# Seven half products per pair of blocks for gate and up of the first feed-forward, with modulation rows between VectorE's weighings

**Profile.** One profiled execution on the slowest core, in us unless ns is written; L12 is line 12 of the kernel. 1 busy time (PEld: TensorE's weight loads), 2 busy tenths in 40 slices (PEclk: granted clock), 3 DMA queues, 4 the chain that ended last, 5 costly groups with the idle time before them and its releaser, 6 DMA issues.

```text
span 2209.9 us, 20051 instructions
## 1 busy us (share of the span) xinstructions
PE 1976.1 (89%) x7886; PEld 1127.9 (51%) x7886; DVE 621.7 (28%) x1149; ACT 291.6 (13%) x659; POOL 85.2 (4%) x123
## 2 busy tenths in 40 slices
PE   8999999899999999998999999999999876555664
PEld 5444464344444443644688888887888421111111
DVE  6881483354450301003521102125222300000001
ACT  2200280100000000203410000014001200000000
POOL 1110000010002300000000000000000000000000
PEclk9999999999999999999999999999999987888877
DMA  9771202255557211312144543442363699999997
GB/s 350 263 251 48 76 1 79 86 190 168 170 173 204 91 66 50 105 48 77 42 150 150 176 140 128 155 139 93 119 226 132 262 414 422 422 422 422 422 421 297
DMA packets 86005, 422.50 MB, mean 191 GB/s; under 512 B 9841, under 2 KB 9969, under 8 KB 60913
## 3 DMA queue, kind: packets, MB, share of 16 engines
q1 hardware_dynamic: 70416, 364.10, 44.2%
q0 software_dynamic: 15520, 57.45, 8.0%
HBM read 420.47 MB, written 2.95 MB: 192 GB/s over the span
## 4 chain that ended last, share of the span: by engine, by line
PE 76%; DMA 17%; DVE 5%; issue 1%; ACT 1%; SPq 0%; DVEq 0%; ACTq 0%
PE ps L604 55%; DMA hT<-in_up 6%; PE ps L662 5%; DMA hT<-in_down 5%; DMA hT<-in_gate 4%; PE ps L1000 4%; PE ps L720 2%; PE ps L753 2%; PE ps L777 2%; DVE small L1554 1%; PE ps L766 1%; DVE aux L1453 1%; PE ps L679 1%; DMA aux<-in_ada 1%; PE ps L711 1%
## 5 line engine op out<-in xcount | busy, mean ns | idle before, releaser
L604 PE MATMUL ps<-xn,ring 128*128 128x256 f32 (+1 forms) x2432 | 768.5, 478 | 7.0 <-ACT xn L1112 5.7
L604 PEld LDWEIGHTS ps<-xn,ring 128*128 128x128 f32 x2432 | 463.0, 191 | 308.7 <-issue 267.6
L604 PE MATMUL ps<-big,ring 128*128 128x256 f32 (+1 forms) x1088 | 314.6, 452 | 11.3 <-DMA ring<-in_memkv 9.8
L604 PEld LDWEIGHTS ps<-big,ring 128*128 128x128 f32 x1088 | 208.6, 192 | 116.0 <-issue 84.5
L1000 PE MATMUL ps<-ring,aux 128*32 128x512 f32 x768 | 157.8, 746 | 83.2 <-DMA ring<-in_up 29.3
L604 PE MATMUL ps<-aux,ring 128*128 128x257 f32 x704 | 153.4, 381 | 0.0
L604 PEld LDWEIGHTS ps<-aux,ring 128*128 128x128 f32 x704 | 133.8, 190 | 18.9 <-issue 0.4
L1453 DVE SCALAR_TENSOR_TENSOR aux<-aux,scond 128x1024 f32<-128x1024 f32 x112 | 137.4, 1280 | 8.1 <-DMA aux<-in_ada 8.1
L1778 DVE TENSOR_TENSOR work<-work,ps 128x512 f32<-128x512 f32 x8 | 8.3, 1041 | 420.2 <-PE ps L1000 420.2
L1000 PEld LDWEIGHTS ps<-ring,aux 128*32 128x32 f32 x768 | 32.6, 122 | 172.1 <-issue 172.1
L1000 PE MATMUL ps<-ring,work 128*32 128x512 f32 x336 | 76.0, 795 | 41.9 <-DMA ring<-in_down 25.3
(11 more groups left out here) (215 smaller groups left out, 1279.2 us busy)
## 6 DMA issues: line engine op xcount, KB each, us to landing
ring<-in_gate SPq DMA_DIRECT2D x48, 1024.0 KB, 15.1
ring<-in_up SPq DMA_DIRECT2D x48, 1024.0 KB, 15.3
ring<-in_gu SPq DMA_DIRECT2D x88, 512.0 KB, 3.5
ring<-in_down SPq DMA_DIRECT2D x42, 1024.0 KB, 15.5
aux<-in_ada POOLq DMA_DIRECT2D x64, 512.0 KB, 4.4
ring<-in_wqkv SPq DMA_DIRECT2D x48, 512.0 KB, 3.6
ring<-in_down SPq DMA_DIRECT2D x32, 704.0 KB, 4.0
ring<-in_win SPq DMA_DIRECT2D x44, 512.0 KB, 3.5
```

The costliest lines, as they stand in the source:

```text
L604: mm = pe.matmul(ps[:, bank(s, c), 0:T], ring[:, slot(s.u0, j), k * P:(k + 1) * P], rhs(kk), start=kk == 0, stop=kk == nk - 1)
```

**Old kernel.**

| what | value |
|---|---|
| median of three runs | 2214.83 us |
| profiled execution, its own time | 2211.71 us |
| its span | 2209.9 us |
| mean granted TensorE clock | 0.957 of full speed |
| PE busy | 1976.1 us (89%) |
| DVE busy | 621.7 us (28%) |
| ACT busy | 291.6 us (13%) |
| chain that ended last | PE 76%, DMA 17%, DVE 5%, ACT 1% |
| L604 within that chain | 55% |

**Computes.**

```python
def swiglu(h, w_gate_up, w_down):
    gu = h @ w_gate_up
    g, u = jnp.split(gu, 2, axis=-1)
    return (jax.nn.silu(g) * u) @ w_down

def first_block(...):
    h, hc = x, ctx
    for i in range(DEPTH):                       # DEPTH = 2
        sh_m, sc_m, g_m, sh_f, sc_f, g_f = (t[:, None, :] for t in adaln(c, ada_w[i], ada_b[i]))
        csh_m, csc_m, cg_m, csh_f, csc_f, cg_f = adaln(c_ctx, ada_w[i], ada_b[i])
        ...                                      # attention; h = h + g_m * y, hc likewise
        h = h + g_f * swiglu(modulate(rmsnorm(h, norm_ffn[i]), sh_f, sc_f), ffn_w_gate_up[i], ffn_w_down[i])
        if not last:
            hc = hc + cg_f * swiglu(modulate(rmsnorm(hc, norm_ffn[i]), csh_f, csc_f),
                                    ffn_w_gate_up[i], ffn_w_down[i])
```

**Change tried.** In `gu0` the gate unit G and the up unit U of a pair, each cut into the first and second half of the input features, and the tokens, cut into context and latent and into the same halves of features, form a 2 x 2 by 2 x 2 block product. Eight half products are replaced by seven (each four matmuls of 256 columns). VectorE forms sums of the token blocks once (`sum_tokens`) and three sums and one difference of weight blocks per pair (`sum_weights`), and puts the products together (`pair_products`); ScalarE copies the first product out of PSUM before the second is added, and takes silu in two halves of 256 columns (`pair_silus`). One group of 16 modulation units moves from `gu0` to the stages before the first attention, and the other two stand one unit at a time at two places in a pair; the mask and bias loads of the second attention on the GpSimd queue wait until `gu0` has ended. Cut to its core:

```diff
-MOD_FIRST, MOD_EARLY = 16, 48
+MOD_FIRST, MOD_EARLY = 16, 64
...
         sq = work[:, 0:KC * TOK].rearrange("p (k t) -> p k t", k=KC)
         mod_ring = [aux[:, 4096:5120], aux[:, 5120:6144], big[:, 11264:12288]]
-        mod_sums = [aux[:, 2048:4096].rearrange("p (c n) -> p c n", c=2),
-                    aux[:, 6144:8192].rearrange("p (c n) -> p c n", c=2)]
+
+        def mod_sums(group, part):
+
+            at = aux[:, 6144:8192] if part else (work if group else aux)[:, 2048:4096]
+            return at.rearrange("p (c n) -> p c n", c=2)
+
+        third_sum = work[:, 4096:4352]
+        token_sums = [aux[:, 0:1024], aux[:, 1024:2048], None, work[:, 0:1024]]
+        token_sums = [v if v is None else v.rearrange("p (k t) -> p k t", k=4) for v in token_sums]
+        token_sums[2] = xn[:, 0:4, lat]
+        weight_sums = [(aux[:, 2048:2560], aux[:, 2560:3072], aux[:, 3072:3584]),
+                       (aux[:, 3584:4096], work[:, 1024:1536], work[:, 1536:2048])]
...
+            pool.wait_ge(s_used, st["down0"].u0)
 
 
 
...
 
+            def seven(s, ready, between):
+
+
+                T1, T2, T3, T4 = token_sums
+
+                def product(m, dst, weights, tokens, first=True, last=True):
+                    for k in range(4):
+                        mm = pe.matmul(dst, weights[:, k * P:(k + 1) * P], tokens(k), start=first and k == 0,
+                                       stop=last and k == 3)
+                    return mm
+
+                def parts(m):
+                    b = 3 * (m % 2)
+                    gate, up = ring[:, slot(s.u0, 2 * m), 0:UNIT], ring[:, slot(s.u0, 2 * m + 1), 0:UNIT]
+                    return gate, up, ps[:, b, 0:LAT], ps[:, b + 1, 0:LAT], ps[:, b + 1, LAT:TOK], ps[:, b + 2, 0:LAT], \
+                        ps[:, b + 2, LAT:TOK]
+
+                def first(m):
+                    gate, up, p1, p6, p7, p4, p5 = parts(m)
+                    landed(s.u0, 0, 2 * m)
+                    if m >= 2:
+                        pe.wait_ge(s_freeA, s.a0 + m - 1)
+                    for k in range(4):
+                        if m == 0:
+                            pe.wait_ge(ready[0], ready[1] + k)
+                        mm = pe.matmul(p1, gate[:, k * P:(k + 1) * P], xn[:, k, 0:CTX], start=k == 0, stop=False,
+                                       skip_group_check=True)
+                    mm.then_inc(s_p1, 1)
+
+                def second(m):
+                    gate, up, p1, p6, p7, p4, p5 = parts(m)
+                    pe.wait_ge(s_p1sb, m + 1)
+                    for k in range(4, KC):
+                        if m == 0:
+                            pe.wait_ge(ready[0], ready[1] + k)
+                        mm = pe.matmul(p1, gate[:, k * P:(k + 1) * P], xn[:, k, 0:CTX], start=False, stop=k == KC - 1,
+                                       skip_group_check=True)
+                    mm.then_inc(s_p2, 1)
+
+                def others(m):
+                    gate, up, p1, p6, p7, p4, p5 = parts(m)
+                    S1, S2, S4 = weight_sums[m % 2]
+                    landed(s.u0, 0, 2 * m + 1)
+                    if m == 0:
+                        pe.wait_ge(s_tsum, 1)
+                    pe.wait_ge(s_wsum, m + 1)
+                    product(m, p6, S2, lambda k: T2[:, k, :])
+                    product(m, p7, up[:, 0:512], lambda k: T3[:, k, :]).then_inc(s_pq, 1)
+                    if m >= 2:
+                        pe.wait_ge(s_late, m - 1)
+                    product(m, p4, up[:, 512:UNIT], lambda k: T4[:, k, :])
+                    for k in range(4):
+                        mm = pe.matmul(p5, S1[:, k * P:(k + 1) * P], T1[:, k, :], start=False, stop=False,
+                                       skip_group_check=True)
+                    mm.then_inc(s_pq, 1)
+
+                def last(m):
+                    gate, up, p1, p6, p7, p4, p5 = parts(m)
+                    S1, S2, S4 = weight_sums[m % 2]
+                    pe.wait_ge(s_up, m + 1)
+                    for k in range(4):
+                        mm = pe.matmul(p5, S4[:, k * P:(k + 1) * P], xn[:, 4 + k, lat], start=False, stop=k == 3,
+                                       skip_group_check=True)
+                    mm.then_inc(s_used, 2)
+
+                first(0)
+                first(1)
+                second(0)
+                second(1)
+                for m in range(FC):
+                    if m >= 2:
+                        first(m)
+                    others(m)
+                    if m >= 2:
+                        second(m)
+                    last(m)
+                    between(m)
+
             def mod_rows(n):
 
 
...
                     pe.wait_ge(s_freeA, st["k0"].a1)
-                    pe.wait_ge(s_mod, 3)
+                    pe.wait_ge(s_mod, 1)
+                mod_steps({2: 3}, {3: 3})(c)
                 rotate(c, [qk[:, 2 * c, lat], qk[:, 2 * c + 1, lat]], const("rot_a"))
 
             tokens(st["v0"], lambda k, q: xn[:, k, q * P:(q + 1) * P], 4, rotate_two)
             all_read(st["v0"])
             pe.wait_ge(s_ropeD, 8)
+            pe.wait_ge(s_mod, 4)
             attention("da")
             first_heads(st["wo0"])
             norm_whole("n1")
-            rows(st["gu0"], lambda k: xn[:, k, :], TOK, ready=(s_nA, NORM["n1"]["a0"] + 1), straight=True,
-                 between=mod_steps({12 * g + 12: 3 + g for g in range(3)}, {12 * g + 13: 3 + g for g in range(3)}))
+            seven(st["gu0"], (s_nA, NORM["n1"]["a0"] + 1), mod_steps({8: 4, 17: 5}, {9: 4, 18: 5}))
             rows(st["down0"], lambda k: hid[:, k, :], TOK, nk=FC, per_chunk=2, ready=(s_freeD, st["gu0"].d0 + 1))
             norm_whole("n2")
             rows(st["q1"], lambda k: xn[:, k, lat], LAT, ready=(s_nA, NORM["n2"]["a0"] + 1))
...
-            def silu(s, T, beside=None):
...
-                    for m in range(4):
-                        one(i, 2 + m)
+            def pair_silus(s, beside):
+
+                def first(m):
+
+                    act.wait_ge(s_p1, m + 1)
+                    act.activation(second_sum[:, m % 2, :], ps[:, 3 * (m % 2), 0:LAT], ACT.Copy).then_inc(s_p1sb, 1)
+
+                first(0)
+                first(1)
+                for m in range(FC):
+                    b = 3 * (m % 2)
+                    if m >= 2:
+                        first(m)
+                    act.wait_ge(s_p2, m + 1)
+                    if m >= 2:
+                        act.wait_ge(s_freeD, s.d0 + m - 1)
+                    act.activation(silu_out[:, m % 2, 0:CTX], ps[:, b, 0:LAT], ACT.Silu).then_inc(s_freeA, 1)
+                    act.wait_ge(s_late, m + 1)
+                    act.activation(silu_out[:, m % 2, lat], second_sum[:, m % 2, :], ACT.Silu).then_inc(s_gsilu, 1)
+                    if m in beside:
+                        mod_rows(beside[m])
 
             def silu_moved(s):
 
...
+            copy_out(st["v0"], to_values, only=range(3))
+            mod_rows(3)
             act.wait_ge(s_mused, 2 * MOD_EARLY)
-            copy_out(st["v0"], lambda c: vv[:, c % 4, (c // 4) * 512:(c // 4 + 1) * 512])
+            copy_out(st["v0"], to_values, only=range(3, 8))
             attention("da")
             group_sums("subb")
             squares("n1")
             group_sums("n1")
             shift("n1")
-            silu(st["gu0"], TOK, {6 * g + 6: 3 + g for g in range(3)})
+            pair_silus(st["gu0"], {8: 4, 17: 5})
             squares("n2")
             group_sums("n2")
             shift("n2")
...
+            def sum_tokens(shifted):
+
+                T1, T2, T3, T4 = token_sums
+                b11, b12, b21, b22 = xn[:, 0:4, 0:CTX], xn[:, 0:4, lat], xn[:, 4:8, 0:CTX], xn[:, 4:8, lat]
+                dve.wait_ge(s_nA, shifted + 4)
+                link(dve.tensor_tensor(T1, b12, b11, ALU.subtract))
+                dve.wait_ge(s_nA, shifted + 8)
+                link(dve.tensor_tensor(T2, b22, T1, ALU.subtract))
+                link(dve.tensor_tensor(T4, b21, T2, ALU.subtract))
+                dve.tensor_tensor(T3, b22, b12, ALU.subtract).then_inc(s_tsum, 1)
+
+            def sum_weights(s, m):
+
+
+                S1, S2, S4 = weight_sums[m % 2]
+                units = []
+                for n in (2 * m, 2 * m + 1):
+                    dve.wait_ge(s_land[(s.u0 + n) % SLOTS], 16 * ((s.u0 + n) // SLOTS + 1))
+                    units.append(ring[:, (s.u0 + n) % SLOTS, 0:UNIT])
+                gate, up = units
+                if m >= 2:
+                    dve.wait_ge(s_used, s.u0 + 2 * (m - 1))
+                link(dve.tensor_tensor(S1, up[:, 0:512], up[:, 512:UNIT], ALU.add))
+                link(dve.tensor_tensor(S2, S1, gate[:, 0:512], ALU.subtract))
+                dve.tensor_tensor(up[:, 0:512], gate[:, 0:512], up[:, 0:512], ALU.subtract)
+                dve.tensor_tensor(S4, gate[:, 512:UNIT], S2, ALU.subtract).then_inc(s_wsum, 1)
+
+            def pair_products(s, beside):
+
+                n = MOD_EARLY
```

(77 more changed lines are left out.)

**Predicted.** The prediction took TensorE to bound the changed gate and up stage. A gain of 32 to 38 us over 22 pairs, less 4 us at the start, made about 31 us: 2184 us, range 2174 to 2204.

**Effect.** Faster: a run takes 1.5% less time than it did.

| what | before | after |
|---|---|---|
| median of four runs each | 2213.86 us | 2181.75 us |
| profiled execution, its own time | 2211.71 us | 2180.24 us |
| its span | 2209.9 us | 2178.4 us |
| PE busy | 1976.1 us | 1941.4 us |
| DVE busy | 621.7 us | 709.8 us |

The ratio is 0.9853, with a 95% interval of 0.9836 to 0.9869: the kernel became 32 us, about 1.5%, faster. One of the four executions after the change ran at a mean granted clock of 0.351 and took 6824.34 us; the ratio leaves it out, and the other three lie between 2180.21 and 2183.26 us, with a median of 2180.24 us.

A forecast was written before the change was run, and what follows sets the result against it.

The forecast's parts named there:

- TensorE bounds the stage, by the idle time of VectorE beside it: First feed-forward's gate and up: pairs start 13.73 us apart while VectorE idles 6.94 us until TensorE is done.
- 28 narrow matmuls take 12.28 us, a gain of 32 us: Gate and up pairs: 256-column matmuls at 0.439 us each save 1.45 us per pair, 32 us over 22 pairs.
- the 38 us that the forecast gave as its other end: Gate and up pairs: at exactly half a 512-column matmul's time, 1.7 us saved per pair, 38 us in all.
- VectorE's added work stays under TensorE's: Gate and up pairs: VectorE's sums and four weighings take 10.5 us per pair, under TensorE's 12.3 us; few waits.
- The start costs about 4 us: Start of gate and up: token sums, some 3.8 us, and two pairs lacking other matmuls cost about 4 us.
- The moved weighings fit ahead of the first attention: Before the first attention: 16 moved units, 41 us of VectorE, precede rotations that begin late and catch up.
- Later stages only move forward: Stages after gate and up: they start earlier and add no further term to the gain of about 31 us.
- The way to the other side,: Gate and up: handshakes make pairs wait some 2 us, over 14 us each; kernel near 2222 us; slower given 0.07.

**Why the prediction was right.**

The main cause: the stage of gate and up is bound by TensorE, and one of its eight half products is gone. A pair of blocks took 13.73 us with sixteen matmuls of 512 columns and takes 12.085 us with 28 of 256 columns, 0.880 of it (7/8 is 0.875). Over 22 pairs these are 36.2 us. Two kernels show that it is this. With one of the seven products computed twice the stage grew by 37.98 us, which is the length of the added matmuls, and the kernel took 2218.36 us, beside 2215.82 us for the kernel before. With the 16 modulation units moved but gate and up as before it took 2215.99 us. So the half product is the gain, and neither the move nor room beside the matmuls gives any of it.

**TensorE bounds the stage, by the idle time of VectorE beside it: right.** VectorE sat idle 6.94 us of a pair before the change. TensorE stays the bound: in 20 of 22 pairs it waits for nothing, at a granted clock of 1.00 over the steady pairs before and after, which is the level of 2.4 GHz.

**28 narrow matmuls take 12.28 us, a gain of 32 us: right mechanism, size too cautious.** The price of 0.439 us came from 352 matmuls of 257 columns in 154.4 us, a stretch that also holds the sums of a norm. Read from the spacing of its own rows, a matmul of 256 columns takes 0.4316 us. Its 1036 clocks at 2.4 GHz are four per column and a small rest (worked out: 0.4316 x 2400 = 1036, and 4 x 256 = 1024). The term is 36.2 us and not 32, close to the 38 us that the forecast gave as its other end. The Trainium skill, page "FP8 and Floating Point Precision", section "TensorE Precision Notes", says that true FP32 takes four passes through the array; the trace agrees, with these 4.05 clocks per column.

**VectorE's added work stays under TensorE's: right.** It was put at 10.5 us of a pair by adding up durations; in the trace a pair of 12.09 us leaves VectorE idle 1.84 + 0.19 us, so 10.06 us are taken. The sum of durations is an upper bound here, since instructions of 512 elements that do not depend on each other start 0.61 us apart where each lasts 0.69. TensorE may add a pair's last product only when VectorE has read the up rows, the pair's up output so far, out of PSUM. The path from the third product to the up rows, put at 4.8 us against 5.3 us of queued matmuls, also held: in that pair VectorE read the third product from 459.54 us and had the up rows at 463.80 us, and TensorE came to the product that needs them at 464.45 us. But the room is small, and the move of 16 units is what leaves it: with all 48 units beside the pairs these took 12.28 us on average, VectorE's pace, and the kernel took 2190.67 us, 0.9882 of the time before instead of 0.9853, with intervals that just overlap. The move by itself gains nothing: with the old sixteen matmuls beside it the ratio to the kernel before was 0.9996 (0.9985 to 1.0007).

**The start costs about 4 us: right in kind, measured 2.5.** The sums and turns of one modulation group lengthen two pairs by 2.50 us together, before (15.79 and 14.17 us beside 13.73) as after (14.14 and 12.53 beside 12.085); there are three groups before and two after. Take the steady pairs and these groups out of the stage, and 312.01 - 302.06 - 7.50 = 2.45 us are left before, 275.83 - 265.87 - 5.00 = 4.96 us after. TensorE's waits for the up rows in pairs 0 and 1, 0.85 and 0.97 us, are most of the difference; for the token sums it did not wait, since the first products of two pairs stand ahead of them. What was left already before is mostly the clock: behind a wait of 2.00 us the granted clock was 0.86 over the stage's first 16.35 us, some 2.3 us (an estimate, 14% of 16.35), and 0.94 over the first 34.3 us after the change, some 2.1 us.

**The moved weighings fit ahead of the first attention: right, but for their TensorE part, which the sum left out.** VectorE begins the rotations ahead of the first attention at 213.21 us, where it began at 201.75, and has caught up by the third chunk. The first matmul of gate and up stands 2.68 us later, about the 2.50 us of the group's sums and turns that now lie ahead of it. These are missing in the later stage, so that this is nearly a wash; it is also why the stage became shorter by the same 36.2 us as the pairs, though its start costs 2.5 us more. The 2.68 us are of one trace: in the two other kernels with the same move the matmul stood 3.65 and 0.98 us later than before.

**Later stages only move forward: nearly.** The lead is 33.5 us when the down product begins (36.2 - 2.7), and 31.5 us at the end of the span. 0.9 us of it went in the second attention and 0.8 us in the experts, where the two kernels run the same instructions. Over five traces in which nothing there differs by design, the stretch from the second attention block's first product to its output projection took 200.7 to 202.7 us, and the time goes with the granted clock: its mean over the stretch is 0.99 in the shortest, 0.97 in the longest and 0.98 in the three between. The same four matmuls behind the same waits, before and after:

```profile
1030.54 1.13 PE L753 MATMUL ps<-big 64*128 64x512 f32 x4 [2.75 <-ACT work L1165]
...
997.33 2.08 PE L855 MATMUL ps<-big 64*128 64x512 f32 x4 [2.75 <-ACT work L1271]
```

Before, the clock was 1.00 throughout this attention; after, it was 0.50 from 997.0 to 1000.4 us, the level of 1.2 GHz, behind waits of 0.69 and 2.75 us that stand in both traces. So this part of the loss is the clock's; one trace of each kernel does not show whether the change has a part in it. The cause of the loss in the experts stays open.

So the forecast's 31 us, 32 to 38 for the pairs (35 in the middle) less 4, stand beside 36.2 for the pairs, 2.5 for the start, 0.2 for the moved group and 2.0 lost later: 31.5 us between the traced spans, and 32 between the runs. The mechanism was right; that the sum came so near is in part luck, since a gain and a start that were both seen too dark made up for the 2 us lost later. **The way to the other side,** that hand-overs would hold each pair some 2 us, did not come about: TensorE's last product waits for VectorE's up rows in two pairs only, 1.8 us in all.

**What to carry to other kernels.**

Trading matmuls for elementwise sums paid here because TensorE had no waits in the steady pairs and VectorE, once 16 units of other work were moved away, idled beside it for longer than the sums take. Take both from one steady period of the timeline, and move unrelated work of the second engine out of that stage until a rest is left. The price of a narrower matmul is read from the spacing of its own rows in a steady stretch, not from a stage's length, which holds other things. To prove that an engine sets the pace, add one unit of its work: here the stage grew by 37.98 us, the length of four matmuls in each of 22 pairs.

**What the hardware showed unasked.**

A VectorE instruction of 16 elements per partition, the gains after the stage, took 15.4 us before the change. In the trace of before (VectorE by source line, ns min/median/max; the same in the timeline; then GpSimd's mask over the second attention's bias):

```profile
L1473 DVE SCALAR_TENSOR_TENSOR gain<-mod,cols x4: 162/176/15381, 75.1 to 738.3; 128x16 f32<-128x16 f32 x4
...
723.02 15.47 DVE L1473 SCALAR_TENSOR_TENSOR gain<-mod,cols 128x16 f32<-128x16 f32 x2
...
720.90 17.48 POOL L535 TENSOR_TENSOR aux<-aux,cst 128x8192 f32<-128x8192 f32 x1 [3.77 <-DMA aux<-rpb_copies]
```

and of after:

```profile
L1582 DVE SCALAR_TENSOR_TENSOR gain<-mod,cols x4: 165/172/177, 74.8 to 690.4; 128x16 f32<-128x16 f32 x4
...
735.57 17.47 POOL L559 TENSOR_TENSOR aux<-aux,cst 128x8192 f32<-128x8192 f32 x1 [2.95 <-DMA aux<-rpb_copies]
...
745.57 0.48 DVE L1592 SCALAR_TENSOR_TENSOR hT<-ps,mod,hT 128x256 f32<-128x256 f32 x1 [18.01 <-PE ps L628]
```

Before, the gains were begun at 723.02 us, while GpSimd's instruction ran from 720.90 to 738.38, and the first of the two ended with it. After, the mask starts later, meets no such instruction, and the slowest gain takes 177 ns; an instruction that reads one tensor in PSUM and one in SBUF, and a scalar per partition (`mod`), begun amid the mask, took its usual 0.48 us. The Trainium skill, page "SBUF — State Buffer", section "Who interferes with whom", says that a VectorE instruction with two inputs in SBUF contends with a GpSimd instruction that reads SBUF, and one with at most one SBUF input outside the two-port modes does not; both traces agree, as long as the scalar is not counted as an input. It cost nothing: the down product's first chunk reached VectorE only after that, at 741.30 us before the change.
